# One-tile norms, opened banks, zeros and moved modulation sums in a two-block network on one core

## The chip, the cores and the metric

The kernel runs on one core of a Trainium2 chip. The metric is the time of one execution on the device in microseconds (us), lower is better; the time of a kernel is the median of its timed runs. The engines are named PE (matmul), DVE (vector), ACT (scalar), POOL and SP (which here only issues transfers).

## The reference

Two residual blocks of two layers each run over 256 tokens of width 1024, all in float32. Every layer has a mixer (S5 with attention, a conformer convolution, multi-head latent attention, a Hyena convolution) and a convolutional feed-forward (FFN) of width 2816. A vector `c` gives each layer six modulation vectors of 1024 by a 1024x6144 product. The parts that the change touches read:

```python
mod = cs @ mod_w[layer] + mod_b[layer]
sh1, sc1, g1, sh2, sc2, g2 = jnp.split(mod, 6, axis=-1)
h = modulate(rms_norm(x, norm_g[layer, 0]), sh1, sc1)
...
def conformer_conv(h, w_in, b_in, dw_w, dw_b, ln_g, ln_b, w_out, b_out):
    a = h @ w_in + b_in
    a = a[..., :D_CONV] * jax.nn.sigmoid(a[..., D_CONV:])
    a = causal_dwconv(a, dw_w, dw_b)            # 31 taps
    a = jax.nn.silu(layer_norm(a, ln_g, ln_b))
    return a @ w_out + b_out

def conv_ffn(h, w_up, w_gate, dw_w, dw_b, w_down):
    g = causal_dwconv(h @ w_gate, dw_w, dw_b)
    return (jax.nn.silu(g) * (h @ w_up)) @ w_down
```

## The kernel before

Every engine has its own program, written out by hand; engines meet at semaphores alone, and each engine does its own list strictly in the order written. A value is kept with features on the 128 partitions and the 256 tokens along the row: `x` is 8 tiles of 128x256.

**Products.** A float32 product is three matmuls on rounded parts (hi times hi, lo times hi, hi times lo; `three`, L1845). Weights come as 1 MB chunks through three slots: SP loads `raw` (L495), ACT makes `w_hi` (L650), DVE makes `w_lo` (L1095), PE uses both. SP issues a load once the chunk three places before it has both parts. A chunk is 96 or 48 matmuls of a product.

**Norms.** ACT squares tiles, PE sums them over partitions with a matrix of ones (L1785), ACT takes the root (L665), DVE the reciprocal (L1244). Then for pairs of tiles: DVE scales (L1262, `hf`), ACT adds the shift and rounds (L677, `h_hi`), DVE forms the remainder (L1272, `h_lo`). The first product behind a norm waits for one pair of `h` at a time, but computes its first output tile over all four pairs before it begins the second.

**FFN loops.** Four FFNs (ffn0 to ffn3) run a loop of five turns, two steps each: up product, gate product, convolution, down product. During ffn0 and ffn1, DVE also works through 16 modulation blocks each of another layer (`mod_block`, L1123 to L1137). PE turns the sum of each block into a column (`mod_turn`, L1799, three tiny pairs of matmuls) inside the loop.

**The conformer stage** lies between ffn0 and ffn1. Its input product `cm_in` has eight chunks, two for each of four groups p of channels. Of the 31 taps of a group, DVE does 23 (L1564 and L1574) and PE eight (`conv_taps`, L2057, with diagonal matrices that ACT makes, L904). In the gaps behind the taps PE also computes the rest of the modulation (`later`, L2078): 48 pieces of 512 KB that SP loads (L510) into six slots of the arena. Load m waits until piece m-6 has been used. Piece numbers for each gap come from `later_pieces`. After each eighth piece ACT copies the sum (`later_copy`, L884) and PE turns it (`later_turn`, L2066) before the next piece.

For ACT the order in group p is: `hi` of chunk 2p+3, sigmoid of group p, `hi` of chunk 2p+4, the 16 diagonals of p, then the copies of sums. For PE it is: two chunks, `conv_taps(p-1)`, `later(p)`. For SP it is one written list in which chunk loads and later loads alternate:

```python
load_later(0, 6)
load_plain("cm_in", 0, 6)
load_later(6, 12)
load_plain("cm_in", 6, 7)
load_later(12, 18)
load_plain("cm_in", 7)
load_later(18, 20)
load_plain("cm_out", 0, 1)
load_later(20, 27)
load_plain("cm_out", 1, 3)
load_later(27, 48)
load_plain("cm_out", 3)
```

## Time and profile before

| what | value |
|---|---|
| time, median of 3 runs | 1651.62 us (1650.77 to 1657.58) |
| profiled execution | 1647.83 us, span 1646.0 us |
| PE busy | 1495.4 us, 91% of the span |
| DVE busy | 1208.4 us, 73% |
| ACT busy | 724.2 us, 44% |
| mean granted clock of PE | 0.956 of full |
| DMA moved | 307.85 MB, mean 187 GB/s |

The span runs from the first to the last instruction in the trace; the profiled execution's own time is 1.83 us longer. PE is busy nearly always, so its clock and the few places at which it stands decide the time. A granted clock of 1.00 is 2.4 GHz, 0.50 is 1.2 GHz.

### The profile page before, as it was taken

What the parts mean: (1) busy time and instruction counts of PE and PEld (TensorE: products, weight loads), DVE (VectorE), ACT (ScalarE), POOL (GpSimd) and SP (SyncE); (2) the same over time, 40 slices, a digit from 0 to 9 for tenths busy, and PEclk for the clock granted to TensorE, in tenths of its full rate; (3) what the DMA queues carried; (4) which work ended last, traced back from release to release, by engine and by line L of the source; (5) the groups of instructions that cost most, each with busy time, mean ns of one, the idle gap of its engine ahead of it and who ended that gap; (6) DMA issues with size and microseconds to landing.
All of it is one profiled execution on the core that took longest, in us unless ns stands there. A gap on an engine that the chain in (4) does not pass through costs nothing.

```text
span 1646.0 us, 29088 instructions
## 1 busy us (share of the span) xinstructions
PE 1495.4 (91%) x11238; PEld 1348.5 (82%) x11238; DVE 1208.4 (73%) x1913; ACT 724.2 (44%) x949; POOL 52.1 (3%) x38
## 2 busy tenths in 40 slices
PE   4597898999989878999978899999999999899998
PEld 1484488999987668999967766889998877899997
DVE  7998647888879956888875545386666769466665
ACT  2222445444454235443444566354545442355443
POOL 2501200000000000000001000000000000000000
PEclk9698999999999989999979899999999999999999
DMA  8334827878845744878822400335554433245551
GB/s 350 128 103 166 298 99 301 316 297 309 325 163 197 275 193 184 347 294 304 301 111 103 128 14 1 130 106 202 178 185 170 164 119 103 77 149 176 182 182 51
DMA packets 55188, 307.85 MB, mean 187 GB/s; under 512 B 6631, under 2 KB 7688, under 8 KB 30984
## 3 DMA queue, kind: packets, MB, share of 16 engines
q1 hardware_dynamic: 53272, 302.40, 49.6%
q10 hardware_dynamic: 1840, 4.41, 0.9%
q8 instruction: 51, 0.84, 0.2%
q14 instruction: 25, 0.20, 0.0%
HBM read 304.17 MB, written 1.05 MB: 185 GB/s over the span
## 4 chain that ended last, share of the span: by engine, by line
PE 83%; DVE 9%; ACT 4%; issue 2%; DMA 2%; POOL 0%; ACTq 0%; DVEq 0%
PE bank L1845 66%; PE bank L1785 2%; PE bank L2192 2%; PE bank L2057 2%; PE bank L2042 2%; PE bank L2158 2%; DVE rstd L1244 2%; DMA arena<-in_mod_later 1%; DVE hf L1262 1%; DVE h_lo L1272 1%; PE bank L1799 1%; PE bank L2176 1%; PE bank L1811 1%; ACT w_hi L650 1%; PE bank L1896 1%
## 5 line engine op out<-in xcount | busy, mean ns | idle before, releaser
L1845 PE MATMUL bank<-h_hi,w_hi 128*128 128x256 f32 x2184 | 639.4, 293 | 64.1 <-DVE h_lo L1272 53.3
L1845 PE MATMUL bank<-h_lo,w_hi 128*128 128x256 f32 x2184 | 627.9, 287 | 0.0
L1845 PE MATMUL bank<-h_hi,w_lo 128*128 128x256 f32 x2184 | 627.4, 287 | 0.0
L1095 DVE TENSOR_TENSOR w_lo<-raw,w_hi 128x2048 fp32r<-128x2048 f32 x186 | 426.5, 2294 | 135.2 <-ACT w_hi L650 134.1
L1845 PEld LDWEIGHTS bank<-h_hi,w_hi 128*128 128x128 f32 x2184 | 428.5, 196 | 79.4 <-issue 65.8
L1845 PEld LDWEIGHTS bank<-h_lo,w_hi 128*128 128x128 f32 x2184 | 429.7, 197 | 1.1 <-issue 0.7
L1845 PEld LDWEIGHTS bank<-h_hi,w_lo 128*128 128x128 f32 x2184 | 428.9, 196 | 0.0
L650 ACT ACTIVATE w_hi<-raw 128x2048 fp32r<-128x2048 f32 x186 | 355.3, 1911 | 163.9 <-PE bank L1845 117.9
L1845 PE MATMUL bank<-a_hi,w_hi 128*128 128x256 f32 (+1 forms) x760 | 222.5, 293 | 9.9 <-DVE a_lo L1272 3.7
L1845 PE MATMUL bank<-a_lo,w_hi 128*128 128x256 f32 (+1 forms) x760 | 220.2, 290 | 0.0
L1845 PE MATMUL bank<-a_hi,w_lo 128*128 128x256 f32 (+1 forms) x760 | 220.0, 290 | 0.0
L1432 DVE SCALAR_TENSOR_TENSOR arena<-bank,par,arena 128x255 f32<-128x255 f32 (+1 forms) x264 | 109.1, 476 | 123.0 <-ACT arena L824 89.0
L1845 PEld LDWEIGHTS bank<-a_hi,w_hi 128*128 128x128 f32 x760 | 149.1, 196 | 12.7 <-DVE a_lo L1272 3.9
L1845 PEld LDWEIGHTS bank<-a_hi,w_lo 128*128 128x128 f32 x760 | 149.0, 196 | 0.8
L1845 PEld LDWEIGHTS bank<-a_lo,w_hi 128*128 128x128 f32 x760 | 149.0, 196 | 0.6
L824 ACT ACTIVATE arena<-bank,par 128x256 f32<-128x256 f32 x88 | 44.8, 560 | 170.5 <-PE bank L1845 170.5
L1129 DVE SCALAR_TENSOR_TENSOR arena<-arena,silu_c 128x384 f32<-128x384 f32 x192 | 104.3, 612 | 0.0
L1574 DVE SCALAR_TENSOR_TENSOR hf<-arena,par,hf 128x256 f32<-128x256 f32 x176 | 70.7, 480 | 1.0 <-DVE hf L1574 0.5
L1785 PE MATMUL bank<-sq,ones 128*128 128x256 f32 x208 | 53.8, 403 | 9.4 <-ACT sq L659 9.4
L842 ACT ACTIVATE a_hi<-arena 128x512 fp32r<-128x512 f32 x44 | 27.8, 631 | 67.5 <-DVE arena L1453 67.4
L1785 PEld LDWEIGHTS bank<-sq,ones 128*128 128x128 f32 x208 | 39.7, 201 | 17.3 <-ACT sq L659 12.0
L1244 DVE RECIPROCAL rstd<-std 128x256 f32<-128x256 f32 x15 | 26.3, 1752 | 37.2 <-ACT std L665 37.2
(265 smaller groups left out, 1486.6 us busy)
## 6 DMA issues: line engine op xcount, KB each, us to landing
raw<-in_stream SPq DMA_DIRECT2D x186, 1024.0 KB, 4.9
arena<-in_mod_stream SPq DMA_DIRECT2D x64, 768.0 KB, 6.4
arena<-in_mod_later SPq DMA_DIRECT2D x48, 512.0 KB, 6.8
raw<-in_mod_pe SPq DMA_DIRECT2D x36, 512.0 KB, 5.8
arena<-in_mod_pe SPq DMA_DIRECT2D x12, 512.0 KB, 12.6
sq<-in_bias SPq DMA_DIRECT2D x8, 256.0 KB, 7.0
x<-in_x_t ACTq DMA_DIRECT2D x1, 1024.0 KB, 9.2
arena<-in_ctx_t SPq DMA_DIRECT2D x1, 1024.0 KB, 4.9
```

Of the source, the lines that this page charges most:

```text
L650: nc.scalar.activation(w_hi[s][:], raw[s][:], ACT.Copy).then_inc(hi_done, 1)
L824: ins = nc.scalar.activation(gate_c[:, e, :], half(4, e), ACT.Identity, scale=par[:, bass.ds(wb[center] + 2 * s + e, 1)], bias=par[:, bass ...
L1095: nc.vector.tensor_tensor(w_lo[s][:], raw[s][:], w_hi[s][:].bitcast(F32), ALU.subtract).then_inc(lo_done, 1)
L1129: ins = nc.vector.scalar_tensor_tensor(acc[:, e, :], w, c, acc[:, e, :], ALU.mult, ALU.add)
L1244: nc.vector.reciprocal(rstd[:], std[:]).then_inc(sem("rstd_ready"), 1)
L1432: ins = nc.vector.scalar_tensor_tensor(o, src, par[:, bass.ds(w[tap] + 2 * s + e, 1)], o, ALU.mult, ALU.add)
L1574: chain.on(nc.vector.scalar_tensor_tensor(hf[:, k, :], padded[:, k, bass.ds(tap, T)], par[:, bass.ds(wt + k + DT * tap, 1)], hf[:, k, :], ...
L1785: ins = nc.tensor.matmul(bank[7][:, 0:T], ones[:], sq[:, k, :], start=(k == 0), stop=(k == 2 * pairs - 1))
L1845: ins = nc.tensor.matmul(out_, l, r, start=first and n == 0, stop=last and n == 2, **kw)
L2042: ins = nc.tensor.matmul(bank[2 * part + ft][:], dft[:, part, t, ft * P:(ft + 1) * P], sources[part][:, t, 512 * s_:512 * s_ + 512], start ...
L2057: nc.tensor.matmul(half(p % 3, e), diag[n], padded[:, 2 * p + e, t0:t0 + T], start=(t == 0), stop=(t == PE_TAPS - 1)).then_inc(sem("diag_u ...
L2158: nc.tensor.matmul(bank[u % 4][:], q_head[0:n, h, t * P:(t + 1) * P], k_head[0:n, h, :], start=True, stop=True)\
```

## The change

The change has six parts. The modulation sums of the FFN loops go to a place of their own (`mod_keep`), and PE turns them in the gaps of norms outside the loops. The six slots of the later pieces take the arena place where blocks of ffn0 had lain, so their first loads wait for the last block; no later piece is left in the gap ahead of `cm_in`, and the 48 pieces are spread anew. A norm scales, rounds and subtracts by single tiles, not pairs. The first product behind a norm opens its banks with a matmul of zeros and then takes each pair of `h` for all its output tiles. The last pair of squares is done tile by tile. PE multiplies zeros in the gap ahead of ffn, `cm_out` and `hy_in`.

```diff
-        LATER = FREE + START_SLOTS * HALF
-        later_w = [at(LATER + i * PM_COLS, PM_COLS) for i in range(LATER_SLOTS)]
-        later_acc = [at(LATER + LATER_SLOTS * PM_COLS + i * T, T) for i in range(2)]
-        both_wide = at(LATER + LATER_SLOTS * PM_COLS + 2 * T, DT, 32)
+        later_w = [at(i * PM_COLS, PM_COLS) for i in range(LATER_SLOTS)]
+        later_acc = [at(LATER_SLOTS * PM_COLS + i * T, T) for i in range(2)]
+        MOD_KEEP = FREE + START_SLOTS * HALF
+        mod_keep = at(MOD_KEEP, MOD_BLOCKS * MOD_COLS)
+        both_wide = at(MOD_KEEP + MOD_BLOCKS * MOD_COLS, DT, 32)
...
-            return range((0, 6, 14, 22, 30, 40)[p], (6, 14, 22, 30, 40, 48)[p])
+            return range((0, 0, 9, 18, 29, 40)[p], (0, 9, 18, 29, 40, 48)[p])
...
-                    if m >= LATER_SLOTS:
+                    if m < LATER_SLOTS:
+                        sp.wait_ge(sem("mod_used"), MOD_SLOTS + 2 * MOD_BLOCKS)
+                    else:
                         sp.wait_ge(sem("later_used"), m - LATER_SLOTS + 1)
...
+            load_plain("cm_in", 0, 2)
             load_later(0, 6)
-            load_plain("cm_in", 0, 6)
+            load_plain("cm_in", 2, 6)
...
+                    if ready is not None and p == DT // 2 - 1:
+                        act.wait_ge(sem("x_half"), X_HALF[n])
+                        square_tile(n, DT - 2)
                         act.wait_ge(sem("x_ready"), ready + p + 1)
-                    square(n, p)
+                        square_tile(n, DT - 1)
+                    else:
+                        if ready is not None:
+                            act.wait_ge(sem("x_ready"), ready + p + 1)
...
+                k0 = b % MOD_BLOCKS * MOD_COLS
+                parts = [mod_keep[:, bass.ds(k0 + 3 * MOD_COLS * per, MOD_COLS)], part[:, 1, :]]
...
+                tiles = v["kt"]
+
+                def scaled(k):
+                    nc.vector.scalar_tensor_tensor(hf[:, k, :], v["src"][:, k, :], gain(k), rstd[:], ALU.mult, ALU.mult)\
+                        .then_inc(sem("scaled"), 1)
+
+                def lower(k):
+                    dve.wait_ge(sem("upper_ready"), 2 * SCALED[n] + k + 1)
+                    up, low = v["parts"][0][:, k, :].bitcast(F32), v["parts"][1][:, k, :]
+                    if v["l"] is None:
+                        ins = nc.vector.tensor_tensor(low, hf[:, k, :], up, ALU.subtract)
+                    else:
+                        ins = nc.vector.scalar_tensor_tensor(low, hf[:, k, :], mod[:, v["l"], v["sh"] + k:v["sh"] + k + 1], up,
+                                                             ALU.add, ALU.subtract)
+                    if k % 2:
+                        ins.then_inc(sem("h_ready"), 1)
+
+                for k in range(min(3, tiles)):
+                    scaled(k)
+                for k in range(tiles):
+                    lower(k)
+                    if k and k + 2 < tiles:
+                        scaled(k + 2)
...
+            mod_out(1, 6, "mod_b", 0, 18)
             norm(2)
...
+                else:
+                    mod_out(1, 16, "mod_b", 18, 48, 2)
...
+            mod_out(4, 32, "mod_b_2")
...
+            def stay_awake(n):
+
+                for i in range(n):
+                    nc.tensor.matmul(bank[i % 3][:], zeros[:, 0:P], zeros[:], start=True, stop=True)
+
+            def mod_turn(b0, blocks, dst=6):
+
+                for b in blocks:
+                    pe.wait_ge(sem("mod_used"), MOD_SLOTS + 2 * (b0 + b) + 2)
+                    for n in range(3 * b, 3 * b + 3):
+                        ins = nc.tensor.matmul(bank[dst][:, n:n + 1], mod_keep[:, n * P:(n + 1) * P], ones[:, 0:1], start=True, stop=True)
+                    ins.then_inc(sem("mod_turned"), 1)
...
+                if staged is not None:
+                    if late:
+                        pe.wait_ge(staged[0], staged[1][0])
+                    open_banks(fill, tiles // 2)
+                    for j, k in enumerate(order):
+                        if j % 2 == 0:
+                            pe.wait_ge(staged[0], staged[1][j // 2])
+                        for n in range(tiles):
+                            ins = three(half(4 + (fill + n // 2) % 2, n % 2), w_at(q, k, kt, n * P), (hh[:, k, :], hl[:, k, :]),
+                                        False, j == kt - 1, skip_group_check=True)
+                    ins.then_inc(chunk_done, 1)
+                    return
...
+            def open_banks(fill, n):
+
+                for b in range(fill, fill + n):
+                    if b >= 2:
+                        pe.wait_ge(bank_free, b - 1)
+                    nc.tensor.matmul(bank[4 + b % 2][:], zeros[:, 0:P], zeros[:], start=True, stop=False, skip_group_check=True)
...
-            def ffn(f, b0):
+            def ffn(f, b0=None):
...
+                stay_awake(13)
...
+                def first_up_gate(q, staged):
+
+                    for j in range(2):
+                        chunk_ready(q + j)
+                        if f:
+                            pe.wait_ge((sem("conv_done"), sem("act_ready"))[j], done)
+                        nc.tensor.matmul(bank[4 + j][:], zeros[:, 0:P], zeros[:], start=True, stop=False, skip_group_check=True)
+
+                    def pair(j, n, p):
+                        for k in (2 * p, 2 * p + 1):
+                            ins = three(half(4 + j, n), w_at(q + j, k, DT, n * P), (h_hi[:, k, :], h_lo[:, k, :]), False, k == DT - 1,
+                                        skip_group_check=True)
+                        return ins
+
+                    for p in range(DT // 2):
+                        pe.wait_ge(staged[0], staged[1][p])
+                        pair(0, 0, p)
+                        ins = pair(0, 1, p)
+                        if p == DT // 2 - 1:
+                            ins.then_inc(chunk_done, 1)
+                        pair(1, 0, p)
+                    for p in range(DT // 2):
+                        ins = pair(1, 1, p)
+                    ins.then_inc(chunk_done, 1)
...
-                        if b0 is not None and e:
-                            mod_turn(b0 + 1, 9 * i + 3, i, parts=1)
                         down(s - 1, q + 2, i)
-                        if b0 is not None:
-                            mod_turn(b0 + 2 * e, 9 * i + 6 * e, i, parts=1)
+                if f == 0:
+                    mod_turn(b0, range(2, 6))
                 down(10, q0 + 32, last=True)
-                if b0 is not None:
-                    mod_turn(b0 + 15, 45, parts=1)
...
             norm_sum(2)
+            mod_turn(MB[1], (0, 1))
+            mod_turn(MB[1], range(6, 10), 2)
...
+                else:
+                    mod_turn(MB[1], range(10, 16), 2)
...
+            stay_awake(20)
             projection("cm_out", 4, h_of(LAYER_NORM))
-            ffn(1, MB[4])
+            ffn(1)
             norm_sum(5)
+            mod_turn(MB[4], range(0, 8))
 
 
             norm_sum(6)
+            mod_turn(MB[4], range(8, 16))
...
+            stay_awake(17)
```

SP's list in the conformer stage read as follows before. The first two rows are the end of ffn0's loads, `raw` is a chunk, `in_mod_later` a later piece, and "x6" stands for six loads with the same wait.

```order
L495 DMA raw<-in_stream 128x2048 [waits lo_done,hi_done]
L503 DMA arena<-in_mod_stream 128x1536 [waits mod_used] x2
L510 DMA arena<-in_mod_later 128x1024 x6
L495 DMA raw<-in_stream 128x2048 [waits lo_done,hi_done] x6
L510 DMA arena<-in_mod_later 128x1024 [waits later_used] x6
L495 DMA raw<-in_stream 128x2048 [waits lo_done,hi_done]
L510 DMA arena<-in_mod_later 128x1024 [waits later_used] x6
L495 DMA raw<-in_stream 128x2048 [waits lo_done,hi_done]
```

The same place of the changed program:

```order
L497 DMA raw<-in_stream 128x2048 [waits lo_done,hi_done]
L505 DMA arena<-in_mod_stream 128x1536 [waits mod_used] x2
L497 DMA raw<-in_stream 128x2048 [waits lo_done,hi_done] x2
L514 DMA arena<-in_mod_later 128x1024 [waits mod_used] x6
L497 DMA raw<-in_stream 128x2048 [waits lo_done,hi_done] x4
L514 DMA arena<-in_mod_later 128x1024 [waits later_used] x6
L497 DMA raw<-in_stream 128x2048 [waits lo_done,hi_done]
L514 DMA arena<-in_mod_later 128x1024 [waits later_used] x6
L497 DMA raw<-in_stream 128x2048 [waits lo_done,hi_done]
```

Two chunks moved ahead of the first six pieces, which have a new wait; from the second six pieces on, the list of loads is the same as before.

On PE, these rows stood before between the last norm sum of ffn0 and the first chunk of `cm_in` (the first two are norm sums, the rest the first pieces, one matmul of a piece that waits and three behind it).

```order
L1785 MATMUL bank<-sq,ones 128x256 [waits sq_ready]
L1785 MATMUL bank<-sq,ones 128x256
L2078 MATMUL bank<-arena 32x256 [waits later_landed0,both_ready]
L2078 MATMUL bank<-arena 32x256 x3
L2078 MATMUL bank<-arena 32x256 [waits later_landed1]
L2078 MATMUL bank<-arena 32x256 x3
```

In the changed program six turns of blocks stand there, of which these are the first three, and the first pieces have gone behind the taps of the first group (L2120, further down in PE's list), where they are these:

```order
L1809 MATMUL bank<-sq,ones 128x256 [waits sq_ready] x8
L1827 MATMUL bank<-ones,arena 128x1 [waits mod_used]
L1827 MATMUL bank<-ones,arena 128x1 x2
...
L2120 MATMUL bank<-arena 128x256 [waits diag_ready,bank_free]
L2120 MATMUL bank<-arena 128x256 [waits diag_ready] x15
L2141 MATMUL bank<-arena 32x256 [waits later_landed0]
L2141 MATMUL bank<-arena 32x256 x3
...
L2129 MATMUL bank<-ident_sb,arena 128x4 [waits later_copied]
L2129 MATMUL bank<-ident_sb,arena 128x4 x3
L2141 MATMUL bank<-arena 32x256 [waits later_landed2]
L2141 MATMUL bank<-arena 32x256 x3
```

So pieces 0 to 8, not 6 to 13, now stand in the gap behind the first taps, with the turn of the first eight ahead of the ninth. The next product behind them is chunk 4 of `cm_in`.

ACT's rows for group 1 read as follows in the changed program (rounding of chunk 5, sigmoid, rounding of chunk 6, the diagonals, the copy of a sum).

```order
L655 ACTIVATE w_hi<-raw 128x2048 [waits chunk_done,raw_landed0]
L915 ACTIVATE arena<-bank,par 128x256 [waits bank_free,chunk_done]
L915 ACTIVATE arena<-bank,par 128x256
L655 ACTIVATE w_hi<-raw 128x2048 [waits chunk_done,raw_landed1]
L924 ACTIVATE arena<-ident_sb,par 128x128 [waits diag_used] x16
L904 ACTIVATE arena<-bank 128x256 [waits later_used]
```

Their order is that of before, under other line numbers; only the piece count that the copy waits for lies elsewhere in PE's list.

## Rows read from the trace of the kernel before

**Rows 1.** The page: busy us, share of the span, instructions; then the chain's shares.

```profile
PE 1495.4 (91%) x11238; PEld 1348.5 (82%) x11238; DVE 1208.4 (73%) x1913; ACT 724.2 (44%) x949; POOL 52.1 (3%) x38
PE 83%; DVE 9%; ACT 4%; issue 2%; DMA 2%; POOL 0%; ACTq 0%; DVEq 0%
```

**Rows 2.** Windows: span, busy us of PE, PEld, DVE, ACT, POOL; clock, DMA share, GB/s.

```profile
284.15:320.67 36.52, 36.52 (x307) 36.52 (x308) 32.28 (x46) 15.85 (x15) 0.00 (x0) 1.00 0.85 330
252.50:256.00 3.50, 3.44 (x14) 3.08 (x14) 3.32 (x9) 2.09 (x5) 0.00 (x0) 0.51 0.00 0
```

**Rows 3.** Chain in order of time, ffn0: start us, us, what.

```profile
249.67 0.89 DVE hf L1262 x2
...
250.59 0.92 ACT h_hi L677 x2
...
251.53 0.89 DVE h_lo L1272 x2
...
252.56 31.03 PE bank L1845 x240
283.58 0.56 PE bank L1799 x6
284.15 11.61 PE bank L1845 x96
```

**Rows 4.** Chain, end of ffn0.

```profile
456.95 0.80 DVE x L1500 x2
```

**Rows 5.** Chain, first products of hy_in, ffn3 and cm_out.

```profile
1278.01 14.40 PE bank L1845 x96
...
1441.33 20.76 PE bank L1845 x147
...
599.51 13.78 PE bank L1845 x96
```

**Rows 6.** Chain, conformer stage.

```profile
496.38 6.91 PE bank L2057 x32
503.29 1.04 PE bank L2078 x16
...
504.35 4.46 DMA arena<-in_mod_later
...
509.49 11.71 PE bank L1845 x96
...
534.18 11.69 PE bank L1845 x96
...
560.03 7.11 PE bank L2057 x32
...
577.09 5.22 PE bank L2094 x16
```

**Rows 7.** Timeline of SP: start us, us, loads, xcount.

```profile
479.87 0.33 SPq L495 DMA_DIRECT2D raw<-in_stream  x1
503.92 4.31 SPq L510 DMA_DIRECT2D arena<-in_mod_later  x6
508.33 1.38 SPq L495 DMA_DIRECT2D raw<-in_stream  x1
```

**Rows 8.** Timeline of ACT in the same stretch; in brackets its idle time before and the releaser.

```profile
497.14 1.91 ACT L650 ACTIVATE w_hi<-raw 128x2048 fp32r<-128x2048 f32 x1
...
517.82 1.92 ACT L650 ACTIVATE w_hi<-raw 128x2048 fp32r<-128x2048 f32 x1 [13.09 <-DMA raw<-in_stream]
...
524.68 4.77 ACT L904 ACTIVATE arena<-ident_sb,par 128x128 f32<-128x128 f32 x16
529.35 0.36 ACT L884 ACTIVATE arena<-bank 128x256 f32<-128x256 f32 x1
```

**Rows 9.** Timeline of DVE in the same stretch.

```profile
486.84 17.92 DVE L1574 SCALAR_TENSOR_TENSOR hf<-arena,par,hf 128x256 f32<-128x256 f32 x44
```

More of the change, by code:

```diff
@@ L657, in square, with square_tile @@
             def square(n, p):
[L659 removed]
+                nc.scalar.activation(tiles_of(sq, p), tiles_of(NORMS[n]["src"], p), ACT.Square).then_inc(sem("sq_ready"), 2)
+            def square_tile(n, k):
+                nc.scalar.activation(sq[:, k, :], NORMS[n]["src"][:, k, :], ACT.Square).then_inc(sem("sq_ready"), 1)
             def norm_std(n):
@@ L670, in norm_upper @@
                 v = NORMS[n]
-                for p in range(v["kt"] // 2):
-                    act.wait_ge(sem("scaled"), SCALED[n] + p + 1)
-                    for k in range(2 * p, 2 * p + 2):
-                        if v["l"] is None:
-                            ins = nc.scalar.activation(v["parts"][0][:, k, :], hf[:, k, :], ACT.Copy)
-                        else:
-                            ins = nc.scalar.activation(v["parts"][0][:, k, :], hf[:, k, :], ACT.Identity,
-                                                       bias=mod[:, v["l"], v["sh"] + k:v["sh"] + k + 1])
+                for k in range(v["kt"]):
+                    act.wait_ge(sem("scaled"), 2 * SCALED[n] + k + 1)
+                    if v["l"] is None:
+                        ins = nc.scalar.activation(v["parts"][0][:, k, :], hf[:, k, :], ACT.Copy)
+                    else:
+                        ins = nc.scalar.activation(v["parts"][0][:, k, :], hf[:, k, :], ACT.Identity,
+                                                   bias=mod[:, v["l"], v["sh"] + k:v["sh"] + k + 1])
                     ins.then_inc(sem("upper_ready"), 1)
@@ L683, in norm_x @@
                 for p in range(DT // 2):
-                    if ready is not None:
+                    if ready is not None and p == DT // 2 - 1:
+                        act.wait_ge(sem("x_half"), X_HALF[n])
+                        square_tile(n, DT - 2)
                         act.wait_ge(sem("x_ready"), ready + p + 1)
-                    square(n, p)
+                        square_tile(n, DT - 1)
+                    else:
+                        if ready is not None:
+                            act.wait_ge(sem("x_ready"), ready + p + 1)
+                        square(n, p)
                 norm_std(n)
@@ L695, in projection_norm @@
                         hi_upto(Q[name] + c + 3)
+                    if c == 3:
+                        act.wait_ge(sem("x_half"), X_HALF[n])
+                        square_tile(n, DT - 2)
                     act.wait_ge(bank_free, FILL[name] + c + 1)
-                    square(n, c)
+                    if c == 3:
+                        square_tile(n, DT - 1)
+                    else:
+                        square(n, c)
                 norm_std(n)
@@ L1128, in mod_block @@
                             chain_wait(last[e])
-                        ins = nc.vector.scalar_tensor_tensor(acc[:, e, :], w, c, acc[:, e, :], ALU.mult, ALU.add)
-                    if kt == DT // 2 - 1 or kt == DT - 1 and not merge:
+                        ins = nc.vector.scalar_tensor_tensor(parts[e], w, c, parts[e], ALU.mult, ALU.add)
+                    if kt == DT // 2 - 1:
                         ins.then_inc(sem("mod_used"), 1)
@@ L1225, in _, with mod_out @@
             dve.wait_ge(sem("powers_ready"), 1)
-            def mod_out(l, b, name, row, first=0, last=48):
+            def mod_out(l, b, name, first=0, last=48, src=6):
                 dve.wait_ge(sem("mod_turned"), b)
-                bias = par[:, COL[name] + row + first:COL[name] + row + last]
-                link(nc.vector.tensor_tensor(mod[:, l, first:last], bank[6][:, first:last], bias, ALU.add))
+                bias = par[:, COL[name] + 48 + first:COL[name] + 48 + last]
+                link(nc.vector.tensor_tensor(mod[:, l, first:last], bank[src][:, first:last], bias, ALU.add))
             def first_mod_out(g0, g1):
@@ L1791, in norm_sum @@
                     norm_pair(n, p)
-            def mod_turn(b, column, i=None, parts=2):
-                ring = mod_acc
-                pe.wait_ge(sem("mod_used"), MOD_SLOTS + 2 * b + 2 + (0 if i is None else 6 * i))
-                for n in range(3):
-                    for e in range(parts):
-                        ins = nc.tensor.matmul(bank[6][:, bass.ds(column + n, 1)], ring[b % len(ring)][:, e, n * P:(n + 1) * P], ones[:, 0:1],
-                                               start=(e == 0), stop=(e == parts - 1))
-                ins.then_inc(sem("mod_turned"), 1)
+            def stay_awake(n):
[7 more added lines that the diff above has]
+                    ins.then_inc(sem("mod_turned"), 1)
             pe.wait_ge(sem("const_ready"), 1)
@@ L1853, in w_at, with feature_chunk @@
                 return w_hi[s][:, k * w + c0:k * w + c0 + n], w_lo[s][:, k * w + c0:k * w + c0 + n]
-            def feature_chunk(q, fill, kt, hh, hl, staged=None, order=None):
+            def feature_chunk(q, fill, kt, hh, hl, staged=None, order=None, late=False):
                 chunk_ready(q)
```

72 lines of the change are left out of this document (24 added, 48 removed).

## The prediction

> **What bounds the kernel now.** I read the page first. PE is busy for 1495.4 us, DVE for 1208.4 us, and the chain that ended last lies to 83% on PE and to 9% on DVE [rows 1]. So the kernel is bound by PE almost everywhere, and what can be saved is matmul time at a low clock, small work of PE inside dense stretches, and the places at which PE stands. Next I read the windows. A turn of two steps of ffn0's loop takes 36.52 us and PE is busy for all of it at clock 1.00, while DVE is busy for 32.28 us [rows 2]: a loop bound by PE, with DVE close behind. The 3.5 us behind the norm ahead of ffn0 show the clock at 0.51 [rows 2]. That is 1.2 GHz where the loop has 2.4 GHz, and it follows a stretch in which PE had nothing to do: the chain passes through hf, h_hi and h_lo up to 252.42 us [rows 3].
>
> Then I read the chain in order of time through the conformer stage, since the change rearranges loads there. From 503 to 577 us it does not run over DVE's taps, though these are 17.9 us long [rows 9]. It runs over PE's chunks (11.7 us), PE's taps (6.9 us), the later pieces and, in each gap, a wait of PE for a later piece to land (4.46 us in the first) [rows 6]. The timelines of SP and ACT show why. Later loads 6 to 11 had been issued before, out of the early gap, and so chunk 6 of cm_in went off at 479.87 us, and its rounding ran at 497.14 us without a wait. Chunk 7 stands behind later loads 12 to 17, which wait for pieces of the first gap. They start at 503.92 us, chunk 7 goes at 508.33 us, and ACT, idle for 13.09 us, rounds it at 517.82 us [rows 7, 8]. So a chunk behind six pieces that wait is ready 13.9 us after the first of them is let go. In the kernel before this wait is nearly harmless: ACT gets to it one group ahead of need.
>
> **The change part by part: gains.**
>
> Turns out of the loops. Each takes 0.56 us on the chain of ffn0 [rows 3], three in a turn of two steps, so 1.68 of 36.52 us. DVE's 32.28 us still fit into the 34.84 us that are left. I count 4.2 of five turns for each of ffn0 and ffn1, since at the end DVE's updates of x begin at 456.95 us, right behind its last modulation block [rows 4]: there DVE is last, not PE. 2 x 4.2 x 1.68 = 14.1 us. Bounds: 9 (two and a half turns, should DVE become the bound earlier) to 16.8.
>
> First products. At the full clock 96 matmuls take 11.61 us, 0.121 each [rows 3]. The first 240 of ffn0 take 31.03 us, where 240 x 0.121 is 29.0, so 2.0 are lost to the half clock and to the pace of h. DVE makes a pair in 2 x 0.89 = 1.8 us or less; PE uses one up in six matmuls, 0.7 us, before, and in eighteen, 2.2 us, after, so that with opened banks PE isn't held by h any more. Single tiles bring the first pair forward: before it takes 0.89 + 0.92 + 0.89 behind the reciprocal [rows 3], after five half steps instead of six, so 0.5 less. The last square by tile I put at 0.2. Zeros must hold the clock up for this: some 13 to 20 matmuls of 512 columns fill the hole. Sum for ffn0 2.7, for ffn1 the same. ffn3: 147 matmuls in 20.76 us against 17.8, and 0.5, gives 3.5. hy_in: 14.40 against 11.61 us and 0.5, less a little as only twelve matmuls take up a pair, gives 3.0. cm_out: 13.78 against 11.61, whose norm isn't by tiles, I take 1.3 [rows 3, 5]. Sum 13.2 us, bounds 6 (no clock held) to 15.
>
> Elsewhere (ab_in, hy_out, ffn2, the norms behind ffn1, where turns fill the holes): between 0 and ffn0's 2.7 at each of four places, I take the middle, 5.4 us.
>
> Gains together: 14.1 + 13.2 + 5.4 = 32.7 us, between 26 and 38.
>
> **The change part by part: the conformer stage.** The early gap has no pieces any more. Six turns there (3.4 us) and six behind chunk 1 lie in holes that PE had, or replace the wait for the first group; I count them with what the first product wins there as nothing. The early gap's pieces cost nothing before, as PE waited for h there. What the spread does costs much more. Load 6 now waits for piece 0, which PE reaches only behind its first taps (503.29 us in the old time [rows 6]). On SP, chunk 6 of cm_in stands behind loads 6 to 11, so it goes 24 us later than at 479.87, and so does each chunk behind it by one group. ACT rounds chunk 6 ahead of the diagonals of group 1 and of the copy of the first sum, and PE's turn of this sum stands ahead of the ninth piece and thus ahead of chunks 4 and 5. DVE's taps of group 1 stand behind the low part of chunk 6. All three engines stop.
>
> First gap: the first of loads 6 to 11 goes at about 503.9, as load 12 does before. Chunk 6 is ready 13.9 us later, at 517.8; rounding 1.9, diagonals 4.8, copy 0.4, turn and last piece 0.9 [rows 8] make PE leave at 525.8 us instead of 509.49 [rows 6]: +16.3.
>
> Second gap: PE needs 11.7 for its chunks, 6.9 for the taps [rows 6] and some 2.5 more at half clock behind so long a stop (ffn0's first product lost 2.0 behind a shorter one). Then loads 15 to 17 with chunk 7, and 18 and 19 with the first chunk of cm_out, have to land, half a megabyte more than in the first gap, so 14.5 us. ACT then takes 1.9 + 4.8 + 0.4, and PE 1.5 for the turn and two pieces and for the first ones. 21.1 + 14.5 + 8.6 = 44.2 us, where the period before was 534.18 - 509.49 = 24.7 [rows 6]: +19.5.
>
> Third gap: 21.1, then loads 23 to 26 with the next two chunks of cm_out (13.9), then 7.1 and 2 on PE: 44.1 against 560.03 - 534.18 = 25.9 [rows 6]: +18.2. Behind it the fourth gap has one piece more and a half clock, together 1, and from the mean (577.09 us [rows 6]) on, all is as before.
>
> Sum of the stage: 16.3 + 19.5 + 18.2 + 1 = 55 us. Lower bound: with no half clock (-7.5) and landings of 11 instead of 14 us, since six pieces used in a burst let their loads go faster than in the row (-9), 38; upper bound 62. I take 53, near the rows.
>
> The Trainium skill bears on this in "DMA: Bandwidth & Descriptors" (section "Anatomy of one DMA — SWDGE (gpsimd) path"): a semaphore wait happens on the issuing sequencer, before the transfer is dispatched, and a transfer takes 2.0 us and its bytes over 436 GB/s. By that price the six pieces and the chunk, 4.19 MB, would land in an estimated 11.6 us, not 13.9, and the stage would lose some 48 us. It gives the price for another issuing path; no run here has shown this burst yet, and the sum above does without it.
>
> **Sum.** 1647.8 us (the profiled execution) - 32.7 + 53 = 1668. The median of the three runs is 3.8 us above that execution, so 1672 us as a median: +1.2%.
>
> **Rivals.**
>
> The conformer stage isn't held (the other side). If chunk 6 were issued ahead of the wait, or landed before DVE reaches its low part (504.8 us, behind the first taps [rows 9]), the stage would keep the pace of before, with at most 5 us lost, and the time would be 1651.6 - 32.7 + 3 = 1622 us. It decides at an issue of chunk 6 before about 491 us (13.9 earlier). For it: SP's list from the second six pieces on reads as before. Against it: SP's list, in which the load waits for piece 0 by number. A mild form is that only the first gap stalls because loads catch up later: -32.7 + 16.3, 1635 us. Against it, each gap uses nine or eleven pieces and there are six slots. Chance of both 0.10.
>
> The stalls overlap more than I think. If ACT's and DVE's stops run in parallel with the landing of later pieces that cost 4.46 us in the first gap before [rows 6], and the burst lands in 10 us, the stage loses 30 to 38: 1649 to 1657 us. Chance 0.11.
>
> Zeros and turns don't hold the clock. Then the first products keep their half clock, and the gains are the loops, the single tiles and a part of the order, 14.1 + 6 = 20 us: 1672 + 12.7 = 1685 us. For it: PE's clock also falls in places where PE did some work in the hole. Against it: zeros are dense matmuls right up to the first product. Chance 0.14.
>
> DVE bounds the loops. With 32.28 us of work in 34.84 [rows 2] any jitter between the lists comes through; the loops then win 5 instead of 14: 1681 us. It is held in the range and in the forecast's chance.
>
> **How the numbers follow.** Forecast (stage +45 to +62, gains 26 to 38) 0.65; clock not held 0.14; stalls overlap 0.11; stage not held 0.10. I predict 1672 us. The range of 8 in 10 leaves out the last case and the ends of the first: 1650 to 1690 us. About 0.5%, 8 us, is what a measurement of this kernel can tell from no change; its three runs lie up to 6.8 us apart. Slower by more than that (above 1660): the forecast but for its low end, and the clock case, 0.78. Within: most of the overlap case, 0.11. Faster: 0.11.
>
> **What would show it.** ACT should wait for a raw chunk three times between 500 and 610 us, ahead of w_hi, for 14 us or more each, and the copies of sums should follow the diagonals. PE's turn of the sum should wait for that copy for more than 10 us in each of three gaps. DVE's taps of groups 1 to 3 should begin at about 521, 562 and 605 us (shifted by what ffn0 won, some 10 us), instead of 510, 535 and 557. A turn of two steps in ffn0 and ffn1 should take 34.8 us and PE should be at clock 1.00 from the first matmul of ffn0 on. The prediction is wrong if the stage from PE's first taps to the mean takes less than 110 us (before, from 496.38 to 577.09, 80.7 [rows 6]; by the forecast some 135), or if the loops don't shorten.

## The result

The changed kernel takes 1677.79 us (median, 1675.59 to 1679.89) beside 1651.19 us for the kernel before, measured with it; the ratio is 1.0153, 95% interval 1.0121 to 1.0185. It is slower, by 26.6 us or 1.5%, where 1672 us were forecast against 1651.6. The profiled execution took 1679.86 us, with a span of 1678.1.

The page of the changed kernel, the line that answers to [rows 1]:

```profile
PE 1519.3 (91%) x11333; PEld 1358.5 (81%) x11347; DVE 1206.5 (72%) x1914; ACT 726.7 (43%) x958; POOL 52.1 (3%) x38
```

PE's share is what it was; the totals tell nothing of where the 32.1 us between the two profiled executions went. The chain in order of time does. Its rows for ffn0 and the norm ahead of it (start us, us, what), beside [rows 3]:

```profile
246.37 1.76 DVE rstd L1261
...
248.16 1.28 DVE hf L1278 x3
249.44 0.80 DVE h_lo L1287 x2
...
250.28 167.31 PE bank L1872 x1392
```

The reader sees one row of 1392 matmuls where there had been first products with a slow start and a break of 0.56 us three times in each turn of the loop. The chain no longer passes over ACT's rounding, and the first pair is there 2.1 us after the reciprocal, where it took 2.8. In windows (span, busy us by engine, clock, DMA share, GB/s) the three kinds of filled gaps differ:

```profile
247.00:250.20 3.20, 2.38 (x12) 0.88 (x9) 3.16 (x7) 1.30 (x3) 0.00 (x0) 1.00 0.00 0
...
455.38:469.06 13.68, 13.68 (x99) 13.68 (x99) 9.23 (x14) 7.54 (x8) 0.00 (x0) 0.84 0.68 264
...
883.33:890.46 7.13, 7.13 (x50) 7.13 (x48) 5.09 (x10) 2.97 (x6) 0.00 (x0) 0.71 1.01 423
```

The first is the gap ahead of ffn0 with its zeros: clock 1.00. The second is the first product of `cm_in`, behind a gap with turns and no zeros. The third is the stretch of eight turns behind norm 5: PE is busy throughout, at clock 0.71.

The conformer stage in the same chain, beside [rows 6]:

```profile
486.06 6.91 PE bank L2120 x32
492.97 2.77 PE bank L2141 x48
...
496.48 9.60 DMA raw<-in_stream
...
506.11 1.91 ACT w_hi L655
508.01 4.67 ACT arena L924 x16
512.69 0.28 ACT arena L904
...
513.01 1.87 PE bank L2129 x8
514.87 1.01 PE bank L2141 x8
515.89 12.55 PE bank L1872 x96
...
538.95 12.44 DMA raw<-in_stream
...
562.05 13.26 PE bank L1872 x96
...
584.23 7.34 DMA raw<-in_stream
...
606.45 7.15 PE bank L2120 x32
...
625.25 6.21 PE bank L2159 x16
...
651.65 11.78 PE bank L1872 x96
```

Read the first gap downwards: six pieces (2.77 us), then the transfer of a chunk, its rounding, the diagonals, the copy, the turn, the ninth piece, and only then the next product. The timelines of SP and of ACT show the same wait from both sides, beside [rows 7] and [rows 8]:

```profile
493.60 2.78 SPq L514 DMA_DIRECT2D arena<-in_mod_later  x6
496.48 0.39 SPq L497 DMA_DIRECT2D raw<-in_stream  x1
497.97 39.28 SPq L514 DMA_DIRECT2D arena<-in_mod_later  x6
537.35 0.39 SPq L497 DMA_DIRECT2D raw<-in_stream  x1
```

```profile
506.11 1.91 ACT L655 ACTIVATE w_hi<-raw 128x2048 fp32r<-128x2048 f32 x1 [19.17 <-DMA raw<-in_stream]
...
546.39 1.91 ACT L655 ACTIVATE w_hi<-raw 128x2048 fp32r<-128x2048 f32 x1 [33.43 <-DMA raw<-in_stream]
...
591.59 1.91 ACT L655 ACTIVATE w_hi<-raw 128x2048 fp32r<-128x2048 f32 x1 [33.33 <-DMA raw<-in_stream]
```

Chunk 6 went at 496.48 us instead of 479.87, behind pieces 6 to 11, and chunk 7 at 537.35 instead of 508.33, since SP stood 39 us within six loads of pieces. In the list of waits of this stretch (engine and line, waited for, us in total, times, longest), ACT waits for chunks and PE's turn waits for ACT's copy:

```profile
ACT w_hi L655 <- DMA raw<-in_stream: 88.3, 4, 33.4
PE bank L2129 <- ACT arena L904: 48.6, 5, 17.7
```

From these chains the balance is drawn up by stretches, each between the first matmuls of two products (us; before and after).

| stretch | before | after | difference |
|---|---|---|---|
| start to first chunk of cm_in | 467.46 | 455.38 | -12.1 |
| first chunk of cm_in to first of cm_out | 132.05 | 196.27 | +64.2 |
| cm_out, ffn1, norms 5 to 7 (to 880.63, 922.39) | 281.12 | 270.74 | -10.4 |
| latent attention and ffn2 (to 1278.01, 1318.17) | 397.38 | 395.78 | -1.6 |
| Hyena layer (to 1441.33, 1476.27) | 163.32 | 158.10 | -5.2 |
| ffn3 and end (to 1646.0, 1678.1) | 204.67 | 201.83 | -2.8 |

All stretches but one became shorter, by 32.1 us together; the conformer stage took it back twice. Each column is a single execution, so a few us of a difference can be scatter: the spans differ by 32.1 us, the medians by 26.6.

### The profile page after: what moved, and what is told of

Read it like the earlier page. It is cut to its first block, busy times and chain, and to the rows that moved or that the text cites. A ratio compares the mean times of both kernels' runs of the same rounds, so it can differ in the third digit from the quotient of the medians.

```text
span 1678.1 us, 29222 instructions
## 1 busy us (share of the span) xinstructions
PE 1519.3 (91%) x11333; PEld 1358.5 (81%) x11347; DVE 1206.5 (72%) x1914; ACT 726.7 (43%) x958; POOL 52.1 (3%) x38
## 4 chain that ended last, share of the span: by engine, by line
PE 77%; DVE 11%; ACT 4%; DMA 3%; issue 3%; POOL 0%; DVEq 0%; ACTq 0%; SPq 0%
PE bank L1872 60%; PE bank L1809 2%; DMA raw<-in_stream 2%; PE bank L2260 2%; DVE w_lo L1115 2%; PE bank L2120 2%; PE bank L2103 2%; DVE hf L1278 1%; PE bank L2226 1%; ACT w_hi L655 1%; DVE rstd L1261 1%; PE bank L2141 1%; PE bank L1827 1%; DVE h_lo L1287 1%; PE bank L2244 1%
## 5 line engine op out<-in xcount | busy, mean ns | idle before, releaser
L1872 PE MATMUL bank<-h_hi,w_hi 128*128 128x256 f32 x2184 | 632.1, 289 | 28.6 <-DVE h_lo L1287 23.6
L1147 DVE SCALAR_TENSOR_TENSOR arena<-arena,silu_c 128x384 f32 (+1 forms) x192 | 104.2, 610 | 0.0
L685 ACT ACTIVATE h_hi<-hf,mod 128x256 fp32r<-128x256 f32 x64 | 31.0, 505 | 51.9 <-DVE hf L1278 51.9
```

What stands on the lines that cost most here:

```text
L1147: ins = nc.vector.scalar_tensor_tensor(parts[e], w, c, parts[e], ALU.mult, ALU.add)
L1872: ins = nc.tensor.matmul(out_, l, r, start=first and n == 0, stop=last and n == 2, **kw)
```

## The experiments

**Chunks first.** SP's list alone is changed.

```diff
-            load_plain("cm_in", 2, 6)
-            load_later(6, 12)
-            load_plain("cm_in", 6, 7)
-            load_later(12, 18)
-            load_plain("cm_in", 7)
-            load_later(18, 20)
+            load_plain("cm_in", 2, 8)
+            load_later(6, 12)
             load_plain("cm_out", 0, 1)
-            load_later(20, 27)
-            load_plain("cm_out", 1, 3)
-            load_later(27, 48)
-            load_plain("cm_out", 3)
+            load_later(12, 15)
+            load_plain("cm_out", 1, 2)
+            load_later(15, 24)
+            load_plain("cm_out", 2)
+            load_later(24, 48)
```

> The changed kernel with one edit in SP's list: in the conformer stage each chunk of weights is loaded as soon as its slot can be free, ahead of the later pieces that wait for a gap (chunks 2 to 7 of cm_in ahead of pieces 6 to 11, cm_out 0 behind piece 11, cm_out 1 behind piece 14, cm_out 2 and 3 behind piece 23). Spread of the pieces, place in the arena, turns and zeros stay those of the changed kernel. Theory (chunks held on SP behind pieces): the three waits of w_hi for a raw chunk (19.2, 33.4 and 33.3 us) go, the stage from the first chunk of cm_in to the first of cm_out falls from 196.3 to about 134 us, and the time from 1677.8 to about 1616 us. Rival (the spread itself, nine or eleven pieces through six slots, is what costs, or the new place of the slots): the stage stays above 180 us and the time above 1660 us.

Measured: 1631.86 us, ratio to before 0.9868 (0.9845 to 0.9891). The waits for raw chunks are gone from the stage, which takes 149.2 us (453.10 to 602.32). So under the new spread holding the chunks cost 47 us of the 64, and the sign of the whole change hung on it. But 134 were expected, not 149. The chain of this kernel shows what is left:

```profile
483.62 6.91 PE bank L2117 x32
490.53 1.04 PE bank L2138 x16
...
491.59 4.61 DMA arena<-in_mod_later
...
499.75 13.96 PE bank L1869 x96
...
529.89 12.71 PE bank L1869 x96
...
602.32 11.77 PE bank L1869 x96
```

The first gap lasts from 490.53 to 499.75, 9.2 us where it was 6.2 [rows 6], and the chunks behind it run in 13.96 us instead of 11.71. That the spread of the pieces costs this is not shown by this run; the run with the old spread tests it.

**Pieces alone.** In the kernel before, the spread and SP's list are those of the change, and nothing else.

```diff
-            return range((0, 6, 14, 22, 30, 40)[p], (6, 14, 22, 30, 40, 48)[p])
+            return range((0, 0, 9, 18, 29, 40)[p], (0, 9, 18, 29, 40, 48)[p])
...
+            load_plain("cm_in", 0, 2)
             load_later(0, 6)
-            load_plain("cm_in", 0, 6)
+            load_plain("cm_in", 2, 6)
```

> The kernel before with two edits alone: the new spread of the 48 pieces over the gaps, and SP's new list of loads; norms by pairs, turns in the loops, no zeros, slots in their old place without the new wait. Theory (the loss is all in this part): the stage from the first taps to the mean grows by about 58 us, as in the changed kernel, and the time goes to about 1711 us. Rival (the moved turns or the order of the first products bring the loss into the stage): within 8 us of 1651 us.

Measured: 1708.91 us, ratio 1.0337 (1.0307 to 1.0367), 55 us over the kernel before, measured with it (1653.85). From the first taps to the mean it takes 139.3 us (497.06 to 636.31), the changed kernel 139.2, the kernel before 80.7. The list of waits in the stage reads

```profile
ACT w_hi L651 <- DMA raw<-in_stream: 88.0, 4, 33.6
```

where the changed kernel's has 88.3. These two edits alone make the whole loss between the taps and the mean; turns, norms, zeros and the new slots have no part in that. The last 5.7 us of the 64.2 lie on both sides of it, and this run does not account for all of them: from the mean to `cm_out` it takes 23.7 us (636.31 to 660.04), where the changed kernel took 26.4 and the kernel before 22.4.

**Copy first.** The changed kernel, with ACT's rounding of chunk 2p+4 behind the diagonals and the first three copies.

```diff
-                hi_upto(q + 4)
...
                     if 8 * g + 7 in later_pieces(p) or p == 3 and g in (3, 4):
                         later_copy(g)
+                    if g == 2:
+                        hi_upto(q + 4)
```

> The changed kernel with one edit on ACT: in each group the 16 diagonals and the copies of the first three sums go ahead of the rounding of chunk 2p+4, not behind it. SP's list is unchanged. If the stop of PE comes by ACT's fixed order (rounding that waits for its chunk, then 4.8 us of diagonals, then the copy), PE leaves the first gap without waiting for chunk 6, at about 499 instead of 515.9 us, and some 5 to 8 us of each period go: 1655 to 1665 us in all. If the landing of the chunks alone sets the pace, ACT's order changes nothing: 1675 to 1680 us.

Measured: 1659.29 us, 18.5 less than the changed kernel. The chain:

```profile
486.15 6.91 PE bank L2120 x32
...
502.32 13.90 PE bank L1872 x96
...
545.64 12.87 PE bank L1872 x96
...
587.87 7.78 PE bank L2120 x32
```

The time is within what was expected if ACT's order matters. PE leaves the first gap 16.2 us after its taps began, where it was 29.8: no wait for chunk 6 is left there. The two periods behind it take 43.3 and 42.2 us instead of 46.2 and 44.4, so ACT's order made most of the first stop (13.6 of 16.7 us), and in the others the held chunks themselves do: there 2.9 and 2.2 us went, where 5 to 8 were expected.

**No zeros.** The kernel with chunks first, without stay_awake.

```diff
-                for i in range(n):
+                for i in range(0):
```

> The kernel of the run with chunks first, without the zeros of stay_awake (13 ahead of each FFN, 20 ahead of cm_out, 17 ahead of hy_in); the opening zeros of banks stay. If the zeros hold the clock up, it falls to 0.5 for 3 to 4 us at the start of ffn0, ffn1, ffn3, hy_in and cm_out, which costs about 1.7 us each, so 7 to 9 us more than with chunks first. If they don't matter (the order of the products alone brings the gain): within 2 us of it.

Measured: 1638.55 us, 6.7 more than with chunks first, measured with it. The first chunks of `cm_out` take 14.20 instead of 11.77 us and those of `hy_in` 14.39 instead of 12.08. The first 3.5 us of ffn0's product have clock 0.64 (252.12 to 255.62), with chunks first 1.00 (248.01 to 251.50). The zeros hold the clock, at just under the price that was expected.

**Old order of the products.** The kernel with chunks first, first products by output tile again.

```diff
-                    open_banks(fill, tiles // 2)
-                    for j, k in enumerate(order):
...
+                    for n in range(tiles):
...
+                        for j, k in enumerate(order):
+                            if n == 0 and j % 2 == 0:
+                                pe.wait_ge(staged[0], staged[1][j // 2])
```

> The kernel with chunks first, with the first products behind norms in the order of before (one output tile over all four pairs of h, then the next), norms by tiles and zeros kept. Theory (PE uses up a pair in 0.72 us, DVE makes one in 1.6): the first tile waits for h, 1.5 to 2.5 us in each of ffn0, ffn1, ffn3, hy_in and cm_out, 8 to 12 us more in all. Rival (once the zeros hold the clock, the order is worth nothing): within 2 us of 1631.9 us.

Measured: 1651.21 us, 19.4 more, twice what was expected. The chain at ffn1 passes through the whole norm, in steps of 0.4 us:

```profile
638.21 0.79 DVE h_lo L1284 x2
639.00 0.40 DVE hf L1275
...
641.77 0.39 DVE h_lo L1284
642.16 0.41 DVE hf L1275
...
643.67 2.41 PE bank L1869 x18
```

From 639.00 to 643.67 us PE can do no more than the first output tile, and the clock falls in such a stretch in spite of the zeros ahead of it: the window from 251.16 to 256.20 us, at the start of ffn0, has clock 0.66. On the chain the stretch from `cm_out` to the product behind norm 7 is 8.1 us longer (606.10 to 881.79 beside 602.32 to 869.90), with ffn1's first product and norms 5 and 6 in it. But 4.1 of the 8.1 lie between the first sum of norm 5 and the product behind norm 6 (23.6 instead of 19.5), where the two programs are alike. And ffn0 begins 3.2 us later, no more than the executions of nine runs that are alike up to there differ among themselves (248.0 to 251.6). The zeros alone don't bring the gain; they need the order that uses up a pair as slowly as DVE makes it. Of the 19.1 us between the two profiled executions some 7 may thus be scatter, which would leave about the 8 to 12 that were expected; how much of the medians' 19.4 us is scatter, no run here separates.

**Turns back.** The kernel with chunks first, and idle turns in the loops of ffn0 and ffn1 as before.

```diff
+            def idle_turn():
+
+                for n in range(3):
+                    nc.tensor.matmul(bank[6][:, 100 + n:101 + n], ones[:], ones[:, 0:1], start=True, stop=True)
...
+                        if f < 2 and e:
+                            idle_turn()
                         down(s - 1, q + 2, i)
+                        if f < 2:
+                            idle_turn()
```

> The kernel with chunks first, with three idle turns (three matmuls of one column each on the matrix of ones, result unused) put back into each turn of the loops of ffn0 and ffn1, where the real ones stood before; the real ones stay in the gaps. Theory (PE bounds the loops, DVE has room): 1.68 us a turn of the loop, 4.2 turns and two loops: 12 to 16 us more. Rival (DVE bounds the loops once the turns are out): 0 to 6 us more.

Measured: 1652.72 us, 20.9 more, where 12 to 16 were expected. From the first product of ffn0 to that of `cm_in` it takes 215.1 us instead of 205.1, from `cm_out` to behind norm 7 277.7 instead of 267.6. Fifteen turns of 0.56 us are 8.4; in ffn0 the rest of the 10 comes at the end of the loop, where the chain now runs over PE and takes in the four real turns:

```profile
445.54 0.56 PE bank L1822 x6
446.10 3.42 PE bank L1829 x24
449.52 8.19 PE bank L1874 x48
```

In the other stretch the rest lies from norm 5 to the product behind norm 6, which took 21.4 us instead of 19.5, though the programs are alike there. PE bounds these loops; DVE has the room that the prediction gave it.

**Turns parted otherwise.** The kernel with chunks first, ffn1's turns 3, 6 and 7 instead of 0, 8 and 8.

```diff
+                if f == 1:
+                    mod_turn(b0, range(0, 3))
...
+            stay_awake(7, 2)
...
-            mod_turn(MB[4], range(0, 8))
+            mod_turn(MB[4], range(3, 9))
...
-            mod_turn(MB[4], range(8, 16))
+            mod_turn(MB[4], range(9, 16))
+            stay_awake(3)
```

> The kernel with chunks first, with the 16 turns of ffn1 parted 3, 6 and 7 (ahead of the last down product, behind the sums of norm 5 and of norm 6) instead of 0, 8 and 8, three zeros behind the last, and seven zeros in the gap ahead of cm_in. If the eight turns hold PE beyond the norm's end and turns don't keep the clock up (7.1 and 5.7 us of turns at clock 0.71 and 0.90, a first product at 0.67): 5 to 9 us less than 1631.9. If these gaps are set by DVE's norms anyway: within 2 us.

Measured: 1635.32 us, and a span of 1628.3 against 1627.3: nothing won. From the sums of norm 5 to the end of the first chunk of `dq` it takes 27.5 us (830.96 to 858.50), with chunks first 27.0 (830.27 to 857.24). Behind norm 6 seven turns now took 6.18 us, 0.147 us an instruction, at clock 0.72; eight had taken 5.29 there, 0.110 us, at clock 0.98. Fewer turns at a lower clock lasted longer. The seven zeros did hold the clock: behind them the first chunk of `cm_in` took 12.02 us at 1.00, where it had been 13.49 at 0.85. In this execution, though, the norm's sums ahead of them took 5.41 us instead of 3.72.

**Old spread.** The kernel with chunks first, with the pieces spread as before the change.

```diff
-            return range((0, 0, 9, 18, 29, 40)[p], (0, 9, 18, 29, 40, 48)[p])
+            return range((0, 6, 14, 22, 30, 40)[p], (6, 14, 22, 30, 40, 48)[p])
...
-            load_plain("cm_in", 2, 8)
-            load_later(6, 12)
+            load_plain("cm_in", 2, 6)
+            load_later(6, 12)
+            load_plain("cm_in", 6, 8)
+            load_later(12, 18)
             load_plain("cm_out", 0, 1)
-            load_later(12, 15)
+            load_later(18, 20)
             load_plain("cm_out", 1, 2)
-            load_later(15, 24)
+            load_later(20, 28)
             load_plain("cm_out", 2)
-            load_later(24, 48)
+            load_later(28, 48)
```

> The kernel with chunks first, and the 48 pieces spread as in the kernel before (6, 8, 8, 8, 10 and 8; six again in the gap ahead of cm_in), with chunk loads still ahead of pieces that wait. Theory (what chunks first did not give back, a stage of 149.2 instead of 132.1 us, is the spread: four gaps of 9.2 to 11.2 us instead of 6.1 to 10.0, and a lower clock behind them): the stage falls to about 134 to 138 us and the time from 1631.9 to 1617 to 1621 us. Rival (the slots' place in ffn0's arena: pieces 0 to 5 are let go only at the last modulation block, and now hold PE ahead of cm_in): the first chunk of cm_in starts 3 us later or more, and the time stays above 1627 us.

Measured: 1617.48 us, ratio 0.9785 (0.9759 to 0.9810).

> The kernel with chunks first and the old spread again, on the same chip as the run with turns behind, since 3 to 4 us are to be told apart: 1613 to 1619 us, 2.0 to 2.3% under the kernel before.

Measured in that second run: 1618.82 us, ratio 0.9811 (0.9785 to 0.9838). It is the fastest kernel of the study. In the first run's trace the stage takes 131.4 us, as before the change (132.05):

```profile
449.61 4.95 PE bank L1826 x36
454.56 4.96 PE bank L2140 x48
459.52 11.82 PE bank L1871 x96
...
495.26 1.04 PE bank L2140 x16
496.32 4.57 DMA arena<-in_mod_later
...
501.57 11.69 PE bank L1871 x96
...
590.87 11.77 PE bank L1871 x96
```

The first gap is 6.3 us again, the chunks 11.7. The rival is right in part: turns and pieces hold PE for 9.9 us behind the last sum of norm 2, and the first chunk starts 13.6 us after the first sum, where it was 9.3 in the changed kernel and 9.0 before.

**Turns in waits, turns behind.** Two ways to empty that gap, both in the kernel with the old spread.

```diff
-            mod_turn(MB[1], range(6, 10), 2)
...
+                    if m in (12, 20):
+                        mod_turn(MB[1], range(6, 11) if m == 12 else range(11, 16), 2)
...
-                else:
-                    mod_turn(MB[1], range(10, 16), 2)
```

> The kernel with chunks first and the old spread, with the turns of ffn0's blocks 6 to 15 moved out of the gaps ahead of cm_in and behind its chunk 1 into two waits of PE for a later piece: blocks 6 to 10 ahead of piece 12, 11 to 15 ahead of piece 20, each time behind pieces that have landed, where PE stood 4.6 and 4.0 us. Theory (turns and pieces together overfill the gap ahead of cm_in, 4.95 and 4.96 us where the norm takes about 9.3 us from its first sum; the gap behind chunk 1 takes 3.9 instead of 1.9): 4 us in the first and 2 us in the second are won and the waits hide the turns, so about 1611 us. Rival (turns run longer than the waits, 0.45 us a block and more at the low clock, and lead to a lower clock for the chunks behind): within 2 us of 1617.5 us.

Measured: 1629.15 us, 10 to 12 more than the two runs with the old spread alone. The gap ahead of `cm_in` is 9.3 us again, but the first later gap grew from 6.3 to 9.8 us and the second from 5.8 to 11.4, and the stage takes 144.9. I had read the row of 4.57 us on the chain as time in which PE stood. It is the time of a load, during which PE goes on with pieces that have landed: the list of waits gives PE 6.9 us of such waits in ten places of the stage, 1.7 at most. And five blocks' turns took 3.5 us (0.70 a block), not the 0.45 a block that was reckoned with.

```diff
-            mod_turn(MB[1], range(6, 10), 2)
...
-                    mod_turn(MB[1], range(10, 16), 2)
+                    mod_turn(MB[1], range(6, 12), 2)
...
-            stay_awake(20)
+            mod_turn(MB[1], range(12, 16), 2)
+            stay_awake(10, 2)
```

> The kernel with chunks first and the old spread, with blocks 6 to 11 of ffn0 turned in the gap behind chunk 1 of cm_in, 12 to 15 in the gap ahead of cm_out with ten zeros instead of twenty, and none but 0 and 1 in the gap ahead of cm_in. Theory (there turns and pieces need 9.9 us behind the last sum, 4 more than the norm; the gap ahead of cm_out has zeros that four turns can replace): the first chunk of cm_in starts 3 to 4 us earlier against the last sum of norm 2, nothing is lost ahead of cm_out, and the time falls by 3 to 4 us against the same kernel with the old places. Rival (pieces that land late, or the clock behind the turns, take it back): within 1.5 us.

Measured: 1621.49 us beside 1618.82, the old spread alone: not faster. In the gap ahead of `cm_in` the chain now waits for pieces (a load of 8.57 us, let go at the last modulation block) and the turns behind chunk 1 take 5.42 us instead of 3.91. What is won in one gap goes to the next: from the first product of ffn0 to that of `cm_out` it takes 340.3 us beside 339.4. That the profiled execution is 5.2 us longer comes from norm 5 to the product behind norm 6 (25.3 us beside 19.9), where the programs are alike.

## Why the prediction was right

The sign and the mechanism came as forecast, and the time within 6 us; one sum of two was too small by a fifth. Part of that closeness is luck. For the profiled execution the sum gave 1668 us, 12 us less than the 1679.9 measured. The forecast then added the 3.8 us by which the median before lay above its profiled execution, and the changed kernel's median lies 2.1 us below its own.

**Gains.** 32.7 us were forecast, 32.1 measured over the five shorter stretches, one execution against another. For ffn0's loop and first product 9.1 us stood in the sum (7.05 and 2.0), and the stretch from its first product to that of `cm_in` is 9.8 us shorter. DVE didn't become the bound (the run with turns back). The clock stayed up at ffn0 by the zeros, as the run without them shows (0.64 instead of 1.00). One term was wrong in kind: turns in the holes of norms 5 and 6 were to win some 1.4 us. They won nothing: 883.33 to 890.46 us has clock 0.71, the turns outlast the gap, and the first product behind them starts 2.4 us later against the first sum of norm 5 (21.6 instead of 19.2). In ten profiled executions with these turns the distance is 19.5 to 25.3 us, so the size of the loss varies from execution to execution, but none is below 19.2.

**The conformer stage.** The steps were named in their order, and each stands in the chain. The signs came too: PE's turn waited 13.8, 17.7 and 16.1 us for the copy in the three gaps, and DVE's taps of groups 1 to 3 began at 511.0, 556.3 and 597.5 us, where 521, 562 and 605 were named, less some 10. From the first taps to the mean it took 139.2 us, where some 135 were named. By gaps, forecast and measured, from the rows above and [rows 6]: first +16.3 and +16.7, second +19.5 and +21.5, third +18.2 and +18.6, fourth +1 and +1.7. Their sum is 58.5 where the steps gave 55 and 53 were taken. To that come 4.0 us behind the mean and 1.8 us ahead of the first taps, both set to nothing. Of the first, 2.1 us are the norm's sums behind the last pieces, at a low clock (5.63 us at 0.64 where they had taken 3.57 at 1.00), and 1.0 the sums of the mean (6.21 for 5.22). The second is six turns behind chunk 1 in a hole of 1.9 us (3.9 us). The first product, which was to win this back, took 13.68 us at clock 0.84, about what it took before (13.77); with seven zeros behind the turns ahead of it, it took 12.02 (turns parted otherwise). The terms mis-sized are thus those at zero, 5.7 us together, and the second gap. The stage cost 64.2 us, not 53, and lies outside the bounds that the prediction gave it, 38 to 62.

What the prediction had as one cause is two, and the larger needs the other. Under the new spread the held chunks are 47 us of it (chunks first). The rest of the stage, 17 us, is the new spread: with the old one the stage is back at 131.4 us, though 4.3 us of that reappear ahead of it. But the kernel before has SP's list from the second six pieces on too, with the old spread, and its stage takes 132.05 us: there the list costs next to nothing. The prediction put the gaps' growth by the spread inside the holding and didn't price it alone.

One reading was wrong, without harm to the sum: the 4.46 us of [rows 6] were not a wait of PE. They are the time of a load, and PE meanwhile went on with other pieces; the list of waits of the kernel before (452 to 600 us) has

```profile
PE bank L2078 <- DMA arena<-in_mod_later: 8.2, 8, 2.1
```

so eight waits in all, none longer than 2.1 us.

**The landing of the burst.** From the issue of piece 6 (493.60) to the rounding of chunk 6 (506.11) it took 12.5 us, where the sum used the row's 13.9. The estimate from the price in the Trainium skill, "DMA: Bandwidth & Descriptors" (section "Anatomy of one DMA — SWDGE (gpsimd) path"), was 11.6 us, 0.9 below it; the page states that price for another issuing path. SP's row of 39.28 us for six loads shows where the wait stands: a chunk that needs nothing from the pieces goes 41 us after the one ahead of it. The same section of the Trainium skill states that a semaphore wait happens on the issuing sequencer before dispatch, and this trace agrees.

**The rivals.** Of the other side nothing was seen: ACT waited 19.2, 33.4 and 33.3 us for a chunk, once in each gap. "The stalls overlap", with 30 to 38 us lost, is refuted by the stage's 64.2 us, and "the zeros don't hold the clock" by the run without zeros.

## What to carry to other kernels

When the place of use of a transfer moves, go through the issuing queue from there on: every load behind it inherits its wait, and here a list of loads that read as before from that point on, and a new spread, cost 55 us by themselves. Order such a queue by when a wait can end, not by when data is used. A row of a transfer on the chain is the transfer's time; how long the engine stood is in the list of waits.

## What the runs showed of the hardware

Matmuls of zeros at 512 columns stood at clock 1.00 in the gap ahead of ffn0 (247.00 to 250.20 us), and so did the first 5 us of the product behind them (250.28 to 255.28). Turns of one column did so in one execution and not in another, with PE busy for the whole stretch in both and in the same place: 0.71 in the changed kernel (883.33 to 890.46 us), 1.00 with chunks first (834.00 to 839.25), though the two programs are alike in that part. A turn's instruction took 0.149 us at the one (48 in 7.13) and 0.109 at the other (48 in 5.25). What makes the difference is open. It means that a few us between two traces in such a gap can't be put down to an edit.
